# Attention's second product by features, with values beside ones stationary and the sums inverted over 64 rows by 512 columns

### Which function is being tuned?

```python
def attn_probs(s, sink):
    if sink is None:
        return jax.nn.softmax(s, axis=-1)
    m = jnp.maximum(jnp.max(s, -1, keepdims=True), sink)
    e = jnp.exp(s - m)
    return e / (jnp.sum(e, -1, keepdims=True) + jnp.exp(sink - m))
...
def mix_latent(h, cache, p):
    ...
    yb = attend_blocks(qB, jnp.concatenate([gk.astype(kB.dtype), kB], 1),
                       jnp.concatenate([gv.astype(vB.dtype), vB], 1), None)
    ...
    yc = swa_banded(qC, kC, vC, sk.astype(kC.dtype), sv.astype(vC.dtype), _sink(p['sinks']))
    yd = hyena_mixer(du, p)
    return jnp.concatenate([ya, yb, yc, yd], -1) @ p['w_out'], None
```

### What does the change do?

The second product is turned: the values of one head beside 64 columns of ones (128 columns out of `v`, whose row is values, ones, values) are stationary, and up to 512 columns of PT move. The result stands by features: 64 rows of it, and in the other 64 rows the sum, repeated. VectorE inverts those 64 rows by 512 columns into `rb` and multiplies straight into `ymix`; the transposes, their copies and `yt` go. The new step "rn" holds these two or three operations and stands one unit after a head's last "pv". The order of the heads is 0, 2, 1, 3. Some buffers move: `v1` lies on other bytes and GpSimd's memset of it waits for the last key scalings, and `zf` is split in two.

```diff
-                for h in range(4):
+                for h in (0, 2, 1, 3):
...
-            if n >= 3 and U[n - 3][1] == 3 and U[n - 3][5]:
-                out.append(("ty", U[n - 3][0], U[n - 3][2]))
+            if n and U[n - 1][5]:
+                out.append(("rn", n - 1, 0))
...
                 for kt, lo, hi, off in pieces:
-                    for qt in range(lo // 128, hi // 128):
-                        o = off + qt * 128 - lo
-                        y = PE.mm(pb[:, qt * 65:qt * 65 + 65], a["PT"][:, x % 4, o:o + 128], a["v%d" % g][:, kt, hh // 2, 0:65],
-                                  first and qt == 0, last and (kt, qt) == (pieces[-1][0], hi // 128 - 1))
+
+                    y = PE.mm(pb[:, lo:hi], a["v%d" % g][:, kt, hh // 2 * 64:hh // 2 * 64 + 128], a["PT"][:, x % 4, off:off + hi - lo],
+                              first, last and kt == pieces[-1][0])
                 y.then_inc(*self.done("pe_pv", (l, x)))
-            elif kind == "ty":
...
-            elif kind == "pv":
+            elif kind == "rn":
                 g, hh, c, pieces, first, last = U[x]
...
+                v, y = hh // 2 * 64, hh % 2 * 64
+
+                o, rb = B["o", l, g, hh, c], a["rb"][v:v + 64, :]
+                if seen[v]:
+                    DVE.wait_ge(*self.upto("dve_yo", (l, seen[v][-1])))
+                seen[v].append(x)
                 DVE.wait_ge(*self.upto("pe_pv", (l, x)))
...
+                if g:
+                    DVE.wait_ge(*self.upto("act_es", l))
+                    DVE.ts(rb, o[64 - v:128 - v, :], a["es"][64 - v:128 - v, hh:hh + 1], ALU.add).then_inc(*self.done("dve_rd1", (l, x)))
+                    DVE.wait_ge(*self.upto("dve_rd1", (l, x)))
+                    DVE.rec(rb, rb).then_inc(*self.done("dve_rd2", (l, x)))
                 else:
...
+                    DVE.rec(rb, o[64 - v:128 - v, :]).then_inc(*self.done("dve_rd2", (l, x)))
+                DVE.wait_ge(*self.upto("dve_rd2", (l, x)))
+                DVE.tt(self.ymix[y:y + 64, 2 + 2 * g + hh // 2, CH(c)], B["o", l, g, hh, c][v:v + 64, :], a["rb"][v:v + 64, :], ALU.mult
+                       ).then_inc(*self.done("dve_yo", (l, x)))
```

More of the change, by code:

```diff
@@ L240, in declare @@
         for nm, shp in (("ropeCS", [128, 2 * T]), ("gmQ", [64, 2, T]), ("gmK", [64, 1280]), ("dftF", [3, 128, 4096]), ("dftG", [4, 128, 3072]),
-                        ("C0", [NL, 2, 128, 2, 65]), ("ckT", [NL, 2, 128, 256]), ("cv", [NL, 2, 128, 2, 2, 65])):
+                        ("C0", [NL, 2, 128, 2, 65]), ("ckT", [NL, 2, 128, 256]), ("cv", [NL, 2, 128, 2, 192])):
             d[nm] = inp(nm, shp)
@@ L311, in declare @@
         g0 = 16384
-        m0 = at(g0, (a, "q0", [128, 4, T], BF16), (a, "k0", [128, 2, 1280], BF16), (a, "v0", [128, 10, 2, 65], BF16),
-                (a, "PT", [128, 4, 512], BF16), (a, "yt", [128, 2, 4, 256], BF16))
+        m0 = at(g0, (a, "q0", [128, 4, T], BF16), (a, "k0", [128, 2, 1280], BF16), (a, "v0", [128, 10, 192], BF16),
+                (a, "PT", [128, 4, 512], BF16), (a, "rb", [128, 512], F32))
         at(m0, (m, "aqT", [128, 2, T], BF16), (m, "ktok", [128, 8, 256], BF16), (m, "qs", [128, 2, 2, T], BF16), (m, "akp", [128, 4, T], BF16),
@@ L317, in declare @@
            (m, "wkl", [128, 8, 8], F32), (m, "wkm", [128, 8, 8], F32), (m, "dec", [128, 8, 4], F32), (m, "e0", [128, 2, 2], F32),
-           (m, "mst", [128, 64], F32), (m, "scl", [128, 16], F32), (a, "rd", [128, 2, 4], F32), (a, "es", [128, 4], F32))
+           (m, "mst", [128, 64], F32), (m, "scl", [128, 16], F32), (a, "es", [128, 4], F32))
         m["call"] = m["wkall"] = m["wkl"]
@@ L327, in declare @@
         at(8192, (m, "hf", [128, 8, 256], F32))
-        at(m0 - 8192, (a, "t10", [128, 2, 512], F32), (a, "tb0", [128, 2, 512], F32))
+        at(4096, (a, "tb0", [128, 2, 512], F32))
+        at(m0 - 6144, (a, "t10", [128, 2, 512], F32))
         at(qs0, (a, "cs0", [128, 2, T], F32))
         at(r0, (m, "snap", [128, 2, 2, 65], F32), (m, "sq1", [128, 2, 256], F32), (m, "dsm", [128, 2, 8], F32), (m, "ssn", [128, 2, 4], F32))
-        at(qs0, (a, "k1", [128, 2, 1280], BF16), (a, "v1", [128, 10, 2, 65], BF16))
+        at(qs0, (a, "k1", [128, 2, 1280], BF16))
+        at(m0 + 4096, (a, "v1", [128, 10, 192], BF16))
         at(akp0, (a, "q1", [128, 4, T], BF16))
@@ L336, in declare @@
         at(m0, (a, "kout1", [128, T], F32))
-        at(g0, (h, "x0", [128, 2, T], F32), (h, "vt", [128, T], F32))
-        at(m0, (h, "zf", [128, 2, T], F32))
+        at(g0, (h, "x0", [128, 2, T], F32), (h, "vt", [128, T], F32), (h, "zf1", [128, T], F32))
+        at(m0, (h, "zf0", [128, T], F32))
         at(va0, (h, "zbf", [128, 2, T], BF16))
@@ L802, in mixer_steps @@
                     out.append(x)
-        return out + [("ty", 1, 1)] + [x for x in hy if x] + [("hG", 0, 0), ("hG", 0, 1), ("hG", 1, 0), ("hG", 1, 1)]
+        return out + [("rn", len(U) - 1, 0)] + [x for x in hy if x] + [("hG", 0, 0), ("hG", 0, 1), ("hG", 1, 0), ("hG", 1, 1)]
     def ring(self, name, banks, *freed):
@@ L973, in pe_mix @@
                 if first:
-                    B["o", l, g, hh, c] = self.ring("acc", (6, 7), ("dve_yo", (l, g, hh, c)))
+                    B["o", l, g, hh, c] = self.ring("acc", (6, 7), ("dve_yo", (l, x + (9, 4)[g])))
                 pb = B["o", l, g, hh, c]
@@ L1162, in act_mix @@
                 b0 = B["hu", l, x, i]
-                dst = (h["x0"][:, x, :], h["zf"][:, x, :], h["vt"])[i]
+                dst = (h["x0"][:, x, :], h["zf%d" % x], h["vt"])[i]
                 cw = self.CV + tile * 4
@@ L1173, in act_mix @@
                 ACT.wait_ge(*self.upto("dve_z", (l, x)))
-                ACT.act(h["zbf"][:, x, :], h["zf"][:, x, :], AF.Copy).then_inc(*self.done("act_zb", (l, x)))
+                ACT.act(h["zbf"][:, x, :], h["zf%d" % x], AF.Copy).then_inc(*self.done("act_zb", (l, x)))
             elif kind == "hF":
@@ L1193, in dve_mix @@
     def dve_mix(self, l):
+        seen = {0: [], 64: []}
         DVE, m, a, h, d = self.DVE, self.m, self.a, self.h, self.d
@@ L1391, in dve_mix @@
                 v = B["v", l, i][:, 0:256].rearrange("p (g a b) -> p g a b", g=2, a=2)
-                DVE.cp(a["v0"][:, 2 + i, :, 0:64], v[:, 0, :, :])
+                DVE.cp(a["v0"].rearrange("p t (x b) -> p t x b", b=64)[:, 2 + i, 0:3:2, :], v[:, 0, :, :])
                 DVE.cp(a["v1s"][:, i, :, :], v[:, 1, :, :]).then_inc(*self.done("dve_vp", (l, i)))
-            elif kind == "pv":
+            elif kind == "rn":
                 g, hh, c, pieces, first, last = U[x]
[L1396 to L1400, removed]
-                DVE.wait_ge(*self.upto("pe_pv", (l, x)))
-                if g == 0:
-                    DVE.rec(rd, o[:, :, 64]).then_inc(*self.done("dve_rd2", (l, k)))
-                else:
[L1405 to L1417, removed]
@@ L1419, in dve_mix @@
+                DVE.wait_ge(*self.upto("dve_rd2", (l, x)))
+                DVE.tt(self.ymix[y:y + 64, 2 + 2 * g + hh // 2, CH(c)], B["o", l, g, hh, c][v:v + 64, :], a["rb"][v:v + 64, :], ALU.mult
+                       ).then_inc(*self.done("dve_yo", (l, x)))
             elif kind == "hu":
-                tile, u, dst = i * 2 + x, self.ps2(B["hu", l, x, i]), (h["x0"][:, x, :], h["zf"][:, x, :], h["vt"])[i]
+                tile, u, dst = i * 2 + x, self.ps2(B["hu", l, x, i]), (h["x0"][:, x, :], h["zf%d" % x], h["vt"])[i]
@@ L1431, in dve_mix @@
                 self.after(DVE, ("dve_cv", (l, x, 1)), ("dve_cv", (l, x, 2)))
-                DVE.tt(h["zf"][:, x, :], h["zf"][:, x, :], h["vt"], ALU.mult).then_inc(*self.done("dve_z", (l, x)))
+                DVE.tt(h["zf%d" % x], h["zf%d" % x], h["vt"], ALU.mult).then_inc(*self.done("dve_z", (l, x)))
             elif kind == "ht":
@@ L1456, in dve_mix @@
                 DVE.wait_ge(*self.upto("pe_G", (l, x, i)))
-                DVE.stt(yb, h["zf"][:, i, CH(x)], lp[:, l, self.HB + i:self.HB + i + 1], B["G", l, x, i][:], ALU.mult, ALU.add).then_inc(*self.done("dve_yb", (l, x, i)))
+                DVE.stt(yb, h["zf%d" % i][:, CH(x)], lp[:, l, self.HB + i:self.HB + i + 1], B["G", l, x, i][:], ALU.mult, ALU.add).then_inc(*self.done("dve_yb", (l, x, i)))
                 DVE.wait_ge(*self.upto("dve_yb", (l, x, i)))
@@ L1475, in ctx @@
             q, k, v = a["q%d" % g], a["k%d" % g], a["v%d" % g]
-            POOL.memset(v[:, 2:10, :, 64:65], 1.0).then_inc(*self.done("pool_a0", (l, g)))
+            if g:
+                self.after(POOL, ("pool_kw", (l, 0, 7)), ("pool_kw", (l, 1, 7)))
+            POOL.memset(v[:, 2:10, 64:128], 1.0).then_inc(*self.done("pool_a0", (l, g)))
             if g:
                 POOL.wait_ge(*self.upto("dve_vp", (l, 7)))
-                POOL.cp(v[:, 2:10, :, 0:64], a["v1s"]).then_inc(*self.done("pool_v1", l))
+                POOL.cp(v.rearrange("p t (x b) -> p t x b", b=64)[:, 2:10, 0:3:2, :], a["v1s"]).then_inc(*self.done("pool_v1", l))
             sem = "pool_ctx%d" % g
@@ L1486, in ctx @@
```

(10 more changed lines are left out.)

### Where does the old version spend its time?

How to read it: one execution, slowest core, us unless ns; L and a number is a source line. 1 busy time by engine, 2 the same in 40 slices (tenths; PEclk the granted TensorE clock), 3 DMA queues, 4 the chain that set the end, 5 groups by cost and what they waited for, 6 DMA issues and landing times.

```text
span 1640.7 us, 26111 instructions; the slowest of 8 cores (1630.7 to 1640.7 us)
## 1 busy us (share of the span) xinstructions
PE 1510.6 (92%) x9224; PEld 750.8 (46%) x9224; DVE 594.2 (36%) x1198; ACT 585.4 (36%) x1061; POOL 213.8 (13%) x347
## 2 busy tenths in 40 slices
PE   4899999997877999999999999999877789999996
PEld 1344444455634444444444444446443444444443
DVE  4331111546746443112142111134675555311113
ACT  3341111756744343111151111166675343411114
POOL 1100000313440010000100000022244001000000
PEclk9899999988999999999999999999898999999998
DMA  9988508209753489972396763530303358832032
GB/s 191 197 151 154 100 8 138 51 14 174 125 96 55 88 139 168 173 134 54 55 168 121 135 122 66 84 70 14 94 8 60 59 103 137 154 71 36 1 53 103
DMA packets 31209, 161.02 MB, mean 98 GB/s; under 512 B 3659, under 2 KB 7371, under 8 KB 17260
## 3 DMA queue, kind: packets, MB, share of 16 engines
q0 software_dynamic: 23664, 141.71, 50.2%
q1 hardware_dynamic: 7420, 17.65, 3.3%
HBM read 289.49 MB, written 9.45 MB: 182 GB/s over the span
## 4 chain that ended last, share of the span: by engine, by line
PE 78%; DVE 6%; issue 5%; DMA 5%; ACT 3%; POOL 1%; DVEq 0%; ACTq 0%; POOLq 0%; SPq 0%
PE ps L71 78%; DMA sb_slot<-w_ada 3%; DVE sb_arena L80 2%; ACT sb_arena L77 2%; DVE sb_arena L90 1%; DMA sb_xT<-xT 1%; ACT sb_hT L77 1%; DVE sb_f32s L80 1%; DVE sb_Clo L80 1%; POOL sb_arena L80 1%; PE ps L74 1%; DMA sb_arena<-w_gu 1%; ACT sb_rstd L77 0%; DVE sb_arena L96 0%; DVE sb_arena L93 0%
## 5 line engine op out<-in xcount | busy, mean ns | idle before, releaser
L71 PE MATMUL ps<-sb_hT,sb_slot 128*128 128x512 bf16 x2368 | 537.6, 386 | 10.3 <-ACT sb_arena L77 3.2
L77 ACT ACTIVATE sb_arena<-ps 128x512 bf16<-128x512 f32 (+4 forms) x540 | 284.2, 557 | 555.2 <-PE ps L71 553.8
L71 PE MATMUL ps<-sb_arena 128*128 128x65 bf16 (+4 forms) x2380 | 378.4, 304 | 43.0 <-ACT sb_arena L77 19.5
L71 PEld LDWEIGHTS ps<-sb_hT,sb_slot 128*128 128x128 bf16 x2368 | 231.2, 99 | 294.3 <-issue 36.6
L80 DVE TENSOR_TENSOR sb_arena<-sb_arena,ps 128x512 bf16<-128x512 f32 (+1 forms) x208 | 125.8, 606 | 476.7 <-PE ps L71 461.8
L71 PEld LDWEIGHTS ps<-sb_arena 128*128 128x128 bf16 (+1 forms) x2380 | 192.0, 102 | 224.1 <-issue 74.7
L71 PE MATMUL ps<-sb_hT,sb_arena 128*128 128x512 bf16 x1152 | 252.6, 381 | 2.4 <-DMA sb_arena<-w_gu 2.4
L77 ACT ACTIVATE sb_sqb<-sb_xT 128x512 bf16<-128x512 f32 x112 | 68.8, 625 | 314.7 <-DVE sb_xT L90 308.4
L71 PEld LDWEIGHTS ps<-sb_hT,sb_arena 128*128 128x128 bf16 x1152 | 112.2, 98 | 137.4 <-issue 5.3
L90 DVE SCALAR_TENSOR_TENSOR sb_xT<-ps,sb_Gcoef,sb_xT 128x512 f32<-128x512 f32 x96 | 72.1, 751 | 277.2 <-PE ps L71 277.2
L71 PE MATMUL ps<-sb_arena,sb_slot 128*128 128x512 bf16 x652 | 148.2, 379 | 3.8 <-DVE sb_arena L80 3.8
(11 more groups left out here) (111 smaller groups left out, 874.3 us busy)
## 6 DMA issues: line engine op xcount, KB each, us to landing
sb_slot<-w_ada POOLq DMA_DIRECT2D x26, 1024.0 KB, 11.7
sb_slot<-w_gu POOLq DMA_DIRECT2D x26, 1024.0 KB, 17.6
sb_arena<-w_gu POOLq DMA_DIRECT2D x18, 1024.0 KB, 22.8
sb_arena<-w_down POOLq DMA_DIRECT2D x23, 704.0 KB, 6.6
sb_arena<-w_ada POOLq DMA_DIRECT2D x10, 1024.0 KB, 15.5
sb_slot<-w_in POOLq DMA_DIRECT2D x8, 1024.0 KB, 18.7
sb_slot<-w_down POOLq DMA_DIRECT2D x9, 704.0 KB, 8.2
sb_slot<-dftF POOLq DMA_DIRECT2D x6, 1024.0 KB, 14.2
```

What stands on the lines that cost most here:

```text
L71: return BLANK if self.e is None else self.e.matmul(out, lhsT=lhsT, rhs=rhs, start=start, stop=stop)
L77: return BLANK if self.e is None else self.e.activation(out=out, in_=in_, func=func, bias=bias, scale=scale)
```

### How long did it take before?

| | before |
|---|---|
| median of 3 runs | 1639.63 us (1638.03 to 1639.89) |
| the profiled execution | 1641.83 us |
| its span, slowest core (7) | 1640.7 us |
| spans of the cores | 1630.7 to 1640.7 us |
| PE busy | 1510.6 us (92%) |
| DVE busy | 594.2 us (36%) |
| ACT busy | 585.4 us (36%) |
| POOL busy | 213.8 us (13%) |

### What happened to the run time?

Slower: a run takes 3.3% more time than it did.

The changed kernel takes 1692.77 us (median of 4 runs, 1691.9 to 1698.65), the kernel before 1639.43 us on the same chip (1638.03 to 1639.89): a ratio of 1.0327, 95% interval 1.0307 to 1.0346, 53 us slower. The profiled execution's slowest core is core 6, with a span of 1691.7 us; all cores lie between 1684.2 and 1691.7 us, at granted clocks of 0.959 to 0.964 (before: 0.966 to 0.974).

A forecast was written before the change was run, and what follows sets the result against it. TensorE was taken to lead, in program order, with short waits for VectorE and ScalarE. About +11 us for products less transposes, +4 and +10 us for VectorE: +25 us a layer, +50 us in all, 1690 us, range 1655 to 1735 us.

The forecast's parts named there:

- +22 us for the turned product: Both attention stretches: longer value products less the transposes that go, about +11 us a layer on TensorE.
- +28 us for VectorE: Delays from VectorE's added work beyond the columns: +4 us in the first attention stretch, +10 us in the second, each layer.
- a reciprocal as quick as an ordinary operation: Case of a reciprocal at one element per ns: the columns alone would give about 1660 us.
- The duration of the reciprocal: VectorE's reciprocal of 512 elements a partition: about 5.5 ns an element, some 3 us, 2 to 4 us.
- the blocks hold up the mLSTM steps: First attention stretch: each 3 us reciprocal delays mLSTM steps TensorE waits for, some +4 us a layer beyond the columns.
- +4 us: First attention stretch, a layer: VectorE at about 100 us in 114 delays TensorE by this much beyond the columns.
- +10 us: Second attention stretch, a layer: eight heads add about 31 us to VectorE's 32.1, over the 61 us there.
- The columns: Value products on TensorE: 30,680 columns a layer become 60,416, at 0.22 us per 512 13 us more a layer.
- The transposes: TensorE's 32 transposes a layer that go: they give back some 2 us.

### Why was the prediction right, and which of its terms were not?

- The main cause is VectorE's reciprocal of 64 x 512. With it exchanged for a multiplication of the same size and nothing else, the changed kernel went from 1692.77 to 1635.71 us, from 3.3% slower than the kernel before to 0.5% faster. A reciprocal takes 3.35 us there, the multiplication 0.6 to 0.7 us. Put into the kernel before and used by nobody, 32 reciprocals of 64 x 320 (68 us of VectorE) cost 30 to 34 us.
- The total was right: 1690 us was forecast, 1692.77 us measured. The terms behind it were not, and their errors cancelled: that the sum came so near is luck. The prediction had +22 us for the turned product and +28 us for VectorE. The runs show -9 us for everything but the reciprocal's length and +57 to +62 us for that. With a reciprocal as quick as an ordinary operation the kernel was forecast at about 1660 us; with the multiplication in its place it took 1635.71 us.
- The duration of the reciprocal was estimated at 3 us, with bounds of 2 and 4 us, from 0.18 us against 0.16 us for 4 elements. (The forecast had 5.5 ns an element; from these two times and 1.03 ns for the tensor-tensor operation it is 0.02 / 4 us + 1.03 ns = 6.0 ns, or 3.2 us for 512.) It is 3.35 us. From 941 ns for 128 elements and 3354 ns for 512 it is (3354 - 941) / 384 = 6.3 ns an element, about six times the 1.03 ns of a tensor-tensor operation (0.69 us for 512 elements). The Trainium skill, VectorE: DVE Perf Modes, section "First, the fixed hardware budget", says that the reciprocal runs as an iterative divide with a repeat count of 8. The trace agrees that it is a multiple of an ordinary operation, but shows 6.1 times.
- That the blocks hold up the mLSTM steps that TensorE waits for was right as a mechanism: TensorE has four waits of 4.3 to 5.3 us in the first layer's global attention, each behind a reciprocal, where the longest such wait before was 1.4 us. With the multiplication the same four add up to 8.5 us and not 18.5 us. Its size was the term that was most in error: "+4 us" in the global attention and "+10 us" in the windowed one a layer. Reciprocal against multiplication, the global attention costs 15.6 and 17.8 us in the two layers and the windowed one 17.1 and 13.8 us. For the global attention the forecast counted VectorE's busy time (100 us against the 114 us of the stretch; measured 101 us, but of 138 us) and took what fits in as nearly free. It was not: beside a VectorE that was busy for two thirds, 21 us more in its order (eight reciprocals of 3.35 us where the multiplications take 0.69 us) cost 73 and 84% of their length. Both engines walk one list in order, and VectorE's results are wanted at once.
- For the windowed attention the forecast let VectorE run over: 32 us of work and 31 us more in a stretch of 61 us. But that stretch, from 484 to 545 us, ends before the windowed attention does: in the kernel before the sums of its last two heads are inverted at 557 and 562 us on the same core, and the whole of it takes 88 us. In the changed kernel, on core 6, VectorE is busy there for 77.6 of 97 us and so is not full. TensorE stands idle for 20 us of these 97 us and with the multiplication for 10 of 81 us; one of its products waits 4.5 us until the multiplication behind a reciprocal is through.
- Shorter blocks did not help. With each reciprocal cut into four of 64 x 128, one after each of the next four steps of the attention, and so with 3 us more of VectorE, the global attention took 139.3 and 131.6 us, against 135.6 and 131.4 us with whole ones, and the kernel 1743.14 us. Whether a shorter block by itself gives something back stays open, as each head also ended later.
- Left out was the clock. On core 6 the same TensorE work of the first layer's attention was busy 180.9 us with the reciprocals and 167.0 us with the multiplications, at granted clocks of 0.85 to 0.92 against 0.93 to 1.00: two fifths of the 34.7 us there. Busy time times granted clock is 159 us in both. The Trainium skill, TensorE: Matmul & The Clock Gate, section "HAM oscillation — how this bites in real kernels", describes TensorE falling back to the lower of its two clocks after standing idle and starting the next work slow; the trace agrees, with more idle time and a lower granted clock for the same products.
- The columns were forecast at +13 us a layer. The products do run at 0.22 us for 512 columns (in the changed kernel's trace, core 6, first layer, 116 of 172 score and value products of that width start 0.21 to 0.22 us before the next one). Doubling the columns alone in the kernel before cost 12 to 15 us in both layers together, not 26 us: part of them falls into gaps that TensorE had anyway.
- The transposes were forecast to give back 2 us a layer, their columns. Leaving them out of the kernel before gave 22 to 24 us in all, 11 to 12 us a layer. This is the step that failed outright: it counted their run time and not the waits ahead of them, 4.6, 0.6 and 2.4 us in one layer, although TensorE stops for those too.
- By the ratios the account is +12 us (columns) and -24 us (transposes), where the kernel with the multiplication measured -9 us. The 3 us between are a remainder, smaller than the intervals of the two terms (5 and 7 us to either side); the wider additions and multiplications, the order of the heads and the moved buffers were not measured by themselves. The reciprocal's 62 us on top give the 53 us.

### What carries over to other kernels?

An operation that is small in one layout can be large in another: turning a product moved the sums from 4 to 512 elements a partition, and an operation at 6.3 ns an element then outweighs all that the turn saves. An engine that is a third idle is not free when another in-order engine waits for its results; each us of reciprocal put in its order cost 0.4 to 0.7 us here, and cutting the reciprocals up cost more still. A small step that makes the leading engine wait for another one is worth its wait and not its run time: 64 transposes of about 5 us cost more than 20 us. So this change's turned product is worth keeping only with a cheaper way to one over the sums. With a multiplication in the reciprocal's place, which leaves the division out, it took 1635.71 us, 0.5% less than the kernel before.

### What did the runs show of the hardware that was not expected?

The time of VectorE's reciprocal hardly depends on where it reads or how narrow it writes: 3354 ns from PSUM and 3347 ns from SBUF for 512 elements, and 2135 ns for 320 elements written as bf16, 6.2 ns an element above the 941 ns of 128. These operations have a fixed part, so cutting costs: four additions of 128 columns take 1.40 us where one of 512 takes 0.75 us. And a stall of TensorE is paid more than once: 20.8 us of added idle time came with 13.9 us of slower products behind it.
